# Attention heads as 128-row tiles with spread bias rows, a two-pass norm in the gated mixer, and finer waits at last rows

## What was changed

- Gated mixer: the value half's norm becomes two VectorE passes for each token tile, (v - mean) * gain, then times the root plus bias, in four slots from one weight tile earlier. GpSimd's two passes go. The spatial products wait for the seventh wide tile's reading instead of the eighth's.
- Last rows: `end_rows` of the gated mixer and of the latent attention is entered with one turned pair fewer; the last pair is waited for ahead of the chunks that use it.
- Latent attention: the rotary keys lie in two tiles of 128 rows, one for each side, the other side zero, so the product with the rotary part has 128 rows instead of 64. The query's root moves from the mask step into the exponential's scale; mask and maximum become one VectorE instruction for each token tile.
- Forgetting attention: a head's queries and keys are 128-row tiles. 64 rows hold the head, 32 rows of the query tile a selector row (keys' side: the negated cumulative gates), 32 rows the cumulative gates (keys' side: the selector). One product gives q k + c_q - c_k. The cumulative gates are turned as 128 rows (four copies of 8 columns among 32), copied to SBUF and spread over the heads by four VectorE instructions; the selector rows come by DMA. Queries and keys are turned into separate banks for two heads' pairs at a time and copied side by side, three times by ScalarE and once by VectorE. The bias product goes, and the exponential's table is loaded ahead of the heads.
- The scratch of the squares becomes one float32 row of 1024, which also holds retention's turned queries and keys.

```diff
-    sel = np.zeros((8, 8, P))
-    out["c_sel"] = sel.reshape(8, 8 * P)
+    sel = np.zeros((32, 8, 2 * P))
+    out["c_sel"] = sel
...
-        sq_out = sb("sq_out", [P, TT, D], mybir.dt.bfloat16)
+        sq_out = sb("sq_out", [P, D])
...
-        krt = view(896, S)
+        krt2 = view(12800, 2, S)
...
-        turned = view(o, 8, S)
+        qpad = view(o, 8, S)
+        kpad = fg[:].rearrange("p t (c n) -> p (t c) n", c=4)
+        rqk_t = sq_out[:].rearrange("p (c n) -> p c n", c=4)
...
-        FOX_TURN_BANK = (0, 1, 6, 7)
+        FOX_TURN_BANK = ((0, 1), (6, 7))
...
+            def selectors(pad, base):
+                for e in range(2):
+                    at_ = base[e]
+                    sp.dma_start(pad[at_:at_ + 32, e::2, :], a["c_sel"][:, e::2, :]).then_inc(sem("sel_in"), 16)
+
+            selectors(qpad, (64, 0))
+            mix2_tiles(4, 7)
+
+            sp.wait_ge(*sums("foxk", 1))
+            selectors(kpad, (96, 32))
+            mix2_tiles(7, 8)
...
-                if name == "ln":
-                    pool.wait_ge(sem("ln_in"), 64)
-                    for t in range(TT):
-
-                        pool.wait_ge(sem("v_normed"), t + 1)
-                        step(nc.gpsimd.tensor_tensor(v_sb[:, t, :], v_sb[:, t, :], ln_g, ALU.mult))
-                        nc.gpsimd.tensor_tensor(v_sb[:, t, :], v_sb[:, t, :], ln_b, ALU.add
-                                                ).then_inc(sem("v_ready"), 1)
...
-            nc.scalar.copy(krt, ps[:, 7, 0:S]).then_inc(sem("krt_ready"), 1)
+            for e in range(2):
+                own = slice(64 * e, 64 * e + 64)
+                nc.scalar.copy(krt2[own, e, :], ps[own, 7, 0:S]).then_inc(sem("krt_ready"), 1)
...
+            def fox_turned(pair, qk, pad):
+
+                act.wait_ge(sem("fqk_full"), 2 * pair + qk + 1)
+                for e in range(2):
+                    own = slice(64 * e, 64 * e + 64)
+                    ins = nc.scalar.activation(pad[own, 4 * pair + e:4 * pair + e + 3:2, :],
+                                               ps[own, FOX_TURN_BANK[pair][qk], :].rearrange("p (r n) -> p r n", r=2),
+                                               ACT.Copy, scale=gqk[own, qk:qk + 1])
+                ins.then_inc(sem("fqk_by_act"), 1)
...
-            fox_turned(0)
-            fox_turned(1)
+            fox_turned(0, 0, qpad)
+            fox_turned(0, 1, kpad)
+            nc.scalar.activation(st("table"), half_neg[:, 0:1], ACT.Exp)
             highs(RET_O[0:2])
             mix2_half(6, 0)
-            fox_turned(2)
-            fox_turned(3)
+            fox_turned(1, 0, qpad)
...
-                    dve.wait_ge(*rooted("ln"))
-                if V_TILES <= k < V_TILES + TT:
-                    t = k - V_TILES
-                    nc.vector.tensor_scalar(v_sb[:, t, :], v_sb[:, t, :], mv[:, t, 0:1], st("r_ln")[:, t:t + 1],
-                                            ALU.subtract, ALU.mult).then_inc(sem("v_normed"), 1)
+                    dve.wait_ge(sem("ln_in"), 64)
+                if V_TILES - 1 <= k < V_TILES - 1 + 2 * TT:
+                    t, second = divmod(k - V_TILES + 1, 2)
+                    if not second:
+                        mark(nc.vector.scalar_tensor_tensor(out=v_sb[:, t, :], in0=v_sb[:, t, :], scalar=mv[:, t, 0:1],
+                                                            in1=ln_g, op0=ALU.subtract, op1=ALU.mult))
+                    else:
+                        dve.wait_ge(*rooted("ln"))
+                        settle()
+                        nc.vector.scalar_tensor_tensor(out=v_sb[:, t, :], in0=v_sb[:, t, :], scalar=st("r_ln")[:, t:t + 1],
+                                                       in1=ln_b, op0=ALU.mult, op1=ALU.add).then_inc(sem("v_ready"), 1)
...
+            def mask_max(kind, i, bank, dst):
+
+                mx = st(f"{kind}_mx{i % 2}", TT)
+                for t in range(TT):
+                    cut = slice(0, P) if t == 0 else slice(P, 3 * P)
+                    ins = nc.vector.tensor_tensor_reduce(out=dst[:, cut], in0=ps[:, bank, cut], in1=mask[:, cut], scale=1.0,
+                                                         scalar=NEG, op0=ALU.add, op1=ALU.max, accum_out=mx[:, t:t + 1])
+                ins.then_inc(sem(kind + "_masked"), 1)
+                dve.wait_ge(sem(kind + "_masked"), i + 1)
+                return mx
...
-            nc.vector.tensor_scalar(ncumt, ps[0:8, 3, 0:S], -1.0, None, ALU.mult).then_inc(sem("ncumt_ready"), 1)
+            nc.vector.tensor_copy(cumt, ps[:, 3, 0:S]).then_inc(sem("cumt_read"), 1)
+
+            def spread(e):
+                nk, nq = (slice(64, 96), slice(96, 128)) if e == 0 else (slice(0, 32), slice(32, 64))
+                nc.vector.tensor_scalar(kpad[nk, e::2, :], cumt[nk, :].unsqueeze(1).to_broadcast([32, 4, S]),
+                                        -1.0, None, ALU.mult).then_inc(sem("bias_ready"), 1)
+                nc.vector.tensor_copy(qpad[nq, e::2, :], cumt[nq, :].unsqueeze(1).to_broadcast([32, 4, S])
+                                      ).then_inc(sem("bias_ready"), 1)
+
+            dve.wait_ge(sem("cumt_read"), 1)
+            spread(0)
             decayed(2)
             decayed(3)
+            spread(1)
...
             for i in range(H):
                 fox_masked(i)
+                if i == 0:
+                    dve.wait_ge(sem("gqk_in"), 64)
+                    dve.wait_ge(sem("fqk_full"), 4)
+                    for e in range(2):
+                        side = slice(64 * e, 64 * e + 64)
+                        ins = nc.vector.tensor_scalar(kpad[side, 4 + e:7 + e:2, :],
+                                                      ps[side, FOX_TURN_BANK[1][1], :].rearrange("p (r n) -> p r n", r=2),
+                                                      gqk[side, 1:2], None, ALU.mult)
+                    ins.then_inc(sem("fk_by_dve"), 1)
...
                             if t == 0 and half == 0:
                                 made(slots[c], take(slots[c]))
+                                if turned:
+                                    pe.wait_ge(sem("kt_ready"), turned)
...
-            pe.wait_ge(sem("wide_read"), 2 + 8)
+            pe.wait_ge(sem("wide_read"), 2 + 7)
...
-            pe.wait_ge(sem("kt_ready"), kt_base + GROUPS // 2)
+            pe.wait_ge(sem("kt_ready"), kt_base + GROUPS // 2 - 1)
             count("kt_ready", GROUPS // 2)
-            end_rows(W_OUT, GROUPS, 2)
+            end_rows(W_OUT, GROUPS, 2, kt_base + GROUPS // 2)
...
-                    ins = nc.tensor.matmul(dst, qrt[e:e + ROPE, i // 2, q], krt[e:e + ROPE, keys], start=False, stop=True)
+                    ins = nc.tensor.matmul(dst, qrt[:, i // 2, q], krt2[:, i % 2, keys], start=False, stop=True)
...
-            pe.wait_ge(sem("kt_ready"), count("kt_ready", H // 2))
-            end_rows(WO, H, 5)
+            pe.wait_ge(sem("kt_ready"), count("kt_ready", H // 2) - 1)
+            end_rows(WO, H, 5, seen["kt_ready"])
...
-                ins = nc.tensor.transpose(ps[0:8, 3, t * P:(t + 1) * P], cum[:, t, :], ident[:])
+                ins = nc.tensor.transpose(ps[:, 3, t * P:(t + 1) * P], cum4[:, t, :], ident[:])
...
-                pe.wait_ge(sem("fqk_ready"), (1, 2, 4)[min(i, 2)])
-                bank, e = ps[:, i % 2, :], 64 * (i % 2)
-                q, key = turned[e:e + 64, i // 2, :], turned[e:e + 64, 4 + i // 2, :]
+                pe.wait_ge(sem("fqk_by_act"), 2 if i < 2 else 3)
+                if i == 0:
+                    pe.wait_ge(sem("bias_ready"), 4)
+                if i == 2:
+                    pe.wait_ge(sem("fk_by_dve"), 1)
+                bank = ps[:, i % 2, :]
                 for t in range(TT):
                     dst = bank[:, 0:P] if t == 0 else bank[:, P:3 * P]
-                    keys = slice(0, (t + 1) * P)
-                    nc.tensor.matmul(dst, q[:, t * P:(t + 1) * P], key[:, keys], start=True, stop=False)
-
-                    ins = nc.tensor.matmul(dst, sel[:, i, :], ncumt[:, keys], start=False, stop=True)
+                    ins = nc.tensor.matmul(dst, qpad[:, i, t * P:(t + 1) * P], kpad[:, i, 0:(t + 1) * P], start=True, stop=True)
```

More of the change, by code:

```diff
@@ L179, in build @@
         upto, ones = hid[:, 0, 0:P], hid[:, 0, P:2 * P]
-        sel = gpost[0:8, 0, :].rearrange("k (h q) -> k h q", h=8)
         gret = gpost[:, 1, 0:512]
@@ L186, in build @@
         bfor = sb("bfor", [P, 8])
-        logf, cum = view(o + 5888, 3, TT * 8), view(o + 5936, TT, 8)
-        ncumt = view(o + 5632, S)[0:8]
+        logf, cum4 = view(o + 5888, 3, TT * 8), view(o + 5632, TT, P)
+        cumt = cum4.rearrange("p t n -> p (t n)")
         def extra(k):
@@ L511, in _ @@
             sp.dma_start(gret, a["g_ret_norm_2"][0].partition_broadcast(P)).then_inc(sem("gret_in"), 16)
-            sp.dma_start(sel, a["c_sel"].rearrange("k (h q) -> k h q", h=8)).then_inc(sem("sel_in"), 16)
-            mix2_tiles(4, 8)
+            def selectors(pad, base):
[7 more added lines that the diff above has]
```

(83 more changed lines are left out.)

## What the kernel has to compute

```python
# gated mixer (first layer)
z = gelu(n @ w_in); u, v = split(z, 2)            # halves of 2048
v = layer_norm(v, ln_g, ln_b)
sv = einsum('gtc,bncgd->bntgd', w_s * causal, v) + b_s
m = (u * sv) @ w_out

# latent attention (second layer): 8 heads, 128 plain + 64 rotary columns
q = (rms_norm(n @ w_dq, q_norm_g) @ w_uq)
sc = (q_nope @ k_nope.T + q_rope @ k_rope.T) * 192 ** -0.5
p = softmax(where(k_idx <= q_idx, sc, -1e30)); m = (p @ v) @ w_o

# last block: retention (4 heads of 64), and forgetting attention (8 heads of 64)
q_f, k_f = rmsnorm(q_f, g_fox_q), rmsnorm(k_f, g_fox_k)
c = cumsum(log_sigmoid(f_f + b_forget))           # by token and head
s = q_f @ k_f.T / 8 + c[queries] - c[keys]
o_f = softmax(where(causal, s, -inf)) @ v_f
```

## Baseline

| | before |
|---|---|
| median of three runs | 1442.67 us (1441.01 to 1445.43) |
| the profiled execution | 1443.44 us, span 1441.7 us |
| granted TensorE clock, mean | 0.989 |
| TensorE products, busy | 1399.6 us, 97% of the span |
| VectorE busy | 871.5 us, 60% |
| ScalarE busy | 774.5 us, 54% |
| GpSimd busy | 62.6 us, 4% |
| share of the chain that ended last | TensorE 93%, VectorE 4%, ScalarE 2% |

### One profiled run, no edit

One profiled execution on the slowest core, in us unless ns is written; L12 is line 12 of the kernel. 1 busy time (PEld: TensorE's weight loads), 2 busy tenths in 40 slices (PEclk: granted clock), 3 DMA queues, 4 the chain that ended last, 5 costly groups with the idle time before them and its releaser, 6 DMA issues.

```text
span 1441.7 us, 19377 instructions
## 1 busy us (share of the span) xinstructions
PE 1399.6 (97%) x6460; PEld 1147.4 (80%) x6460; DVE 871.5 (60%) x1332; ACT 774.5 (54%) x1250; POOL 62.6 (4%) x80
## 2 busy tenths in 40 slices
PE   7999999989999998999998999999999999999999
PEld 5888878767888887888887678888877778888887
DVE  6655555856755556655555666555566655675554
ACT  6555556534655545555555456555566555565552
POOL 0000010500000001000001000000001000000000
PEclk9999999999999999999999899999999999999999
DMA  8766626555666654666552156656545552566661
GB/s 269 231 204 211 212 78 226 170 175 161 205 197 201 187 167 130 204 202 191 188 172 78 59 175 198 205 181 193 156 139 156 166 169 93 176 220 191 193 190 50
DMA packets 197344, 251.14 MB, mean 174 GB/s; under 512 B 17734, under 2 KB 136100, under 8 KB 197292
## 3 DMA queue, kind: packets, MB, share of 16 engines
q1 hardware_dynamic: 197168, 250.45, 55.3%
q10 hardware_dynamic: 124, 0.03, 0.0%
HBM read 249.37 MB, written 1.05 MB: 174 GB/s over the span
## 4 chain that ended last, share of the span: by engine, by line
PE 93%; DVE 4%; ACT 2%; issue 1%; DMA 0%; SPq 0%; ACTq 0%; DVEq 0%
PE ps L1827 29%; PE ps L1829 28%; PE ps L1828 28%; DVE wlo L1166 2%; PE ps L1853 2%; PE ps L1951 2%; PE ps L2419 1%; PE ps L2421 1%; ACT whi L588 1%; PE ps L2261 1%; PE ps L2102 0%; PE ps L2260 0%; DVE h L1278 0%; DVE fg L1270 0%; DVE ktlo L1288 0%
## 5 line engine op out<-in xcount | busy, mean ns | idle before, releaser
L1166 DVE SCALAR_TENSOR_TENSOR wlo<-raw,gcol,whi 128x512 fp32r<-128x512 f32 (+1 forms) x600 | 437.0, 775 | 280.2 <-ACT whi L588 278.8
L1827 PE MATMUL ps<-whi,kthi 128*128 128x512 f32 (+2 forms) x1384 | 553.3, 400 | 21.8 <-DVE wlo L1166 12.1
L1829 PE MATMUL ps<-whi,ktlo 128*128 128x512 f32 (+2 forms) x1384 | 542.2, 392 | 0.0
L1828 PE MATMUL ps<-wlo,kthi 128*128 128x512 f32 (+2 forms) x1384 | 541.6, 391 | 0.0
L588 ACT ACTIVATE whi<-raw,gcol 128x512 fp32r<-128x512 f32 (+1 forms) x600 | 398.0, 714 | 241.1 <-PE ps L1829 230.7
L1827 PEld LDWEIGHTS ps<-whi,kthi 128*128 128x128 f32 x1384 | 264.0, 191 | 79.7 <-DVE wlo L1166 11.0
L1829 PEld LDWEIGHTS ps<-whi,ktlo 128*128 128x128 f32 x1384 | 263.8, 191 | 55.2
L1828 PEld LDWEIGHTS ps<-wlo,kthi 128*128 128x128 f32 x1384 | 264.5, 191 | 50.3
L1174 DVE TENSOR_TENSOR wlo<-raw,whi 128x1024 fp32r<-128x1024 f32 x140 | 170.0, 1224 | 112.3 <-ACT whi L592 112.0
L592 ACT CAST whi<-raw 128x1024 fp32r<-128x1024 f32 x140 | 145.5, 1051 | 143.9 <-PE ps L1829 137.1
L1827 PE MATMUL ps<-whi,hthi 128*128 128x512 f32 x400 | 156.1, 390 | 0.0
(11 more groups left out here) (227 smaller groups left out, 846.2 us busy)
## 6 DMA issues: line engine op xcount, KB each, us to landing
raw<-in_ffn_w_gate SPq DMA_DIRECT2D x176, 256.0 KB, 2.9
raw<-in_ffn_w_up SPq DMA_DIRECT2D x176, 256.0 KB, 3.1
raw<-in_ffn_w_down SPq DMA_DIRECT2D x160, 256.0 KB, 3.3
raw<-in_w_in SPq DMA_DIRECT2D x80, 256.0 KB, 3.4
raw<-in_gmlp_w_in SPq DMA_DIRECT2D x64, 256.0 KB, 3.1
raw<-in_w_gate SPq DMA_DIRECT2D x44, 256.0 KB, 2.9
raw<-in_w_up SPq DMA_DIRECT2D x44, 256.0 KB, 3.1
raw<-in_w_down SPq DMA_DIRECT2D x40, 256.0 KB, 3.3
```

Of the source, the lines that this page charges most:

```text
L1166: ins = nc.vector.scalar_tensor_tensor(out=wlo[:, s, cut], in0=raw[:, s, cut], scalar=gcol[:, k:k + 1], in1=f32(whi[:, s, cut]), op0=ALU.m ...
L1827: nc.tensor.matmul(dst, lhs[0], rhs[0], start=first, stop=False)
L1828: nc.tensor.matmul(dst, lhs[0], rhs[1], start=False, stop=False)
L1829: return nc.tensor.matmul(dst, lhs[1], rhs[0], start=False, stop=last)
```

## Measured

Run time went down by 2.4%.

The kernel after takes 1407.67 us (median of 4 runs, 1405.6 to 1410.46), against 1443.97 us before in the same session: ratio 0.9756, 95% interval 0.9736 to 0.9775. That is 36.3 us less, nearly twice the 19.3 us of the sum, and outside the range of 1417 to 1433 us.

What follows compares the result with a forecast made beforehand. TensorE, busy 97% of the span, was taken to bound the kernel. The terms 6.8 + 1.4 + 2.8 + 8.3 summed to 19.3 us saved, nearly all expected: 1424 us, range 1417 to 1433.

Steps and rivals of the forecast that it cites:

- residuals behind GpSimd: Gated mixer: TensorE waits 6.8 us for VectorE's weight residuals, slowed during GpSimd's gain and bias; all 6.8 us come off.
- The two-input VectorE passes: Gated mixer: four passes at about 2.2 us replace two of 1.3; one per weight tile fits beside eight residuals.
- Spatial products without the wait for the last gelu: Gated mixer: spatial products no longer wait for the last tile's gelu, saving 1.4 us.
- Finer waits at the last rows: Rows ending two mixers: the 1.4 us wait for the last turned pair hides behind two finished pairs, saving 2.8 us.
- 8.3 us for the removed product: Forget-gate attention: bias products of 0.41 and 0.62 us a head go, 8.3 us over eight heads.
- leaving the remaining products at their length: Forget-gate attention: padding a head's tile to 128 rows does not alter the time of the remaining products.
- should change nothing by itself: Latent attention: padding the rope rows gains nothing by itself.
- The strongest opposite named: Late mask-and-maximum or half-side copies with table load: TensorE waits 3.5 us in eight heads, about 1451 us; slower 0.03.

## Afterwards

### Why the prediction was right in its direction and wrong in its size

The measured gain is 36.3 us (1443.97 to 1407.67 us), where 19.3 were forecast. Its largest part is TensorE's own time in the two attentions: where all products have 128 rows, instead of short ones among full ones, TensorE no longer pays 0.15 to 0.2 us at each change of the row count, and the forgetting attention has one product where it had two. With a head's product taken apart again into 64 and 32 rows the kernel took 1417.44 us, 9.8 more; with the latent attention's rotary product alone back at 64 rows it took 1413.95 us, 6.3 more. Taking GpSimd out of the gated mixer, alone, gained 9.0 us.

- Gated mixer, residuals behind GpSimd: right. 6.8 us were taken off; with only the norm moved the old kernel took 1434.80 us, 9.0 us less: the waits, about 1 us from the clock, and somewhat more. The cause named was right: four unread GpSimd passes, which no instruction waited for until much later, cost 16.8 us, and each VectorE residual that met one took 5.0 us instead of 0.74. The two-input VectorE passes of 2.35 us fitted beside the residuals, as estimated.
- Spatial products without the wait for the last gelu, 1.4 us: wrong. That wait went, and the next one, for VectorE's first mixing step, grew from 1.0 to 2.6 us.
- Finer waits at the last rows, 2.8 us: right by the traces. The waits of 1.4 and 1.7 us for the last turned pair are absent after; they were not tried alone, and in the latent attention an earlier wait for VectorE's low parts grew from 0.7 to 1.5 us.
- Forgetting attention, 8.3 us for the removed product "leaving the remaining products at their length": this step failed. The remaining product also got shorter, because before, 64 rows, 8 rows and the 128 rows around them changed places five times a head. By the chain a head with its turn fell from 2.55 to 1.04 us, 12.1 us for eight. Of these 1.51 us a head about 0.9 are the five changes and 0.6 the removed product itself, which the forecast had at 1.03. 2 us of the 12.1 are given back, since TensorE, being quicker, now waits 3.5 us for weight residuals and 0.3 us for the outputs' division, where 1.8 us were waited before. The stage gained 11.2 us with 1.7 us from the clock.
- Latent attention, padding "should change nothing by itself": this step failed outright, by the same mechanism. With the rotary product alone put back to 64 rows the kernel took 1413.95 us, 6.3 us more; with the padding alone added to the old kernel it took 1435.95 us, 7.5 us less, of which the clock carries 3 to 4. The profile of before already held the evidence: the same products of 128 and 256 columns take 0.22 and 0.43 us for a pair of passes between products of like rows, and 0.41 and 0.63 us where the row count changes.
- The clock was left out of the sum, a term put at nothing without a reason. The launches of the kernel before had a mean granted clock of 0.989 (23 of them, 0.986 to 0.995), those after 0.995 to 0.999, mean 0.997. A straight line through the 23 launches of before gives 0.97 us for each 0.001 (1447.08 us at 0.987, 1436.13 us at 0.995), so 0.008 is worth about 8 us. In the profiled execution before, TensorE fell to 1.2 GHz seven times before the last microseconds, 30.7 us in all: five times within 2 us behind a wait of 1.3 to 4.0 us (before the spatial products, behind the rotary keys' turn, in the latent attention), and twice, ahead of the retention and at the end of the forgetting attention, with no wait over 0.3 us in the 38 us ahead; after, once, for 3.4 us.

The sum as it came out: 9.0 for the norm, 9.8 for the forgetting attention, 6.3 for the latent one, and by the traces alone 3.1 for the finer waits, together 28 us. The rest, 8 us, is about what the clock would give; but the single-part runs hold some 2.5 us of it already, so that 2 to 3 us, within the scatter of the launches, have no account.

What raised the clock stays open. No part alone did: the norm alone left it at 0.990, the padding alone brought 0.993. In both these traces, which keep the old forgetting attention, the clock fell three times within 80 us of that stage (mean 0.94 there) with TensorE busy for 79.9 us of them; in none of the five traces with the new tiles did it fall there. That points at the old form of this stage, but no run changed that stage alone in the kernel before. Nor did 64-row products bring it down: with the rotary product put back to 64 rows that attention ran at full clock, and the mean was 0.9955; with the products of 64 and 32 rows it was 0.997. The old mask and maximum on VectorE were not tried apart.

The strongest opposite named, late softmax steps on VectorE and ScalarE, did not come: in the latent attention the largest wait for probabilities was 1.5 us before and 1.4 after. The fused mask and maximum takes 0.42 us for 256 columns where mask and maximum took 0.48 and 0.41.

### What to carry to other kernels

Price a small product by the distance between starts in the chain, and compare it with the same shape elsewhere in the same trace: where a pass is longer than its twin, look at the row counts of its neighbours, and pad or merge so that the count doesn't change. Where VectorE seems slow beside GpSimd, look at single instructions: if each takes as long as a GpSimd pass, the pass must go, or be moved off the stretch. When TensorE is busy nearly throughout, count a mean clock below 1 as time that a change may give back, and put it into the range.

### What was not expected of the hardware

- Two TensorE products in a row with different numbers of rows (128 with 64, 64 with 8 or 32) cost 0.15 to 0.2 us at each change; two 64-row products in a row, on the same rows, cost nothing extra (0.22 us for 128 columns, as with 128 rows).
- Two heads on opposite halves of the rows run side by side. The retention of the kernel before makes its first two heads' scores in one go, one head on rows 0 to 63 and the other on rows 64 to 127:

```profile
1108.19 0.64 PE ps L2355 x4
1108.83 0.22 PE ps L2356 x4
```

  The eight passes take 0.86 us; one head alone, four passes, takes 0.63 + 0.22 = 0.85 us elsewhere in the same trace. Pairing heads in this way was not tried in the two attentions. The Trainium skill, page "TensorE: Matmul & The Clock Gate", Part 3, section "The mechanism", says that a weight load overlaps a running product only when the row groups differ (a paragraph earlier it also allows a load into the background weight buffer). The two retention heads agree. The "only" the traces do not bear out: among 128-row products a load starts 0.11 us ahead of its product, while the product before is running, and the passes are the shortest. Nor are other rows enough: the products of 64 and 32 rows lay on different rows and still cost 0.2 us a change. The Trainium skill, the same page, section "Why this matters for your kernels", gives a single product of 32 rows the time of one of 128. No run here has 32-row products behind one another; 64-row products in a row agree, but among other row counts a 32-row product of 128 columns takes 0.41 us instead of 0.22.
- A VectorE residual of 0.74 us takes 5.0 us when it meets a GpSimd pass of 4.8 us, one residual to each pass.
- The kernel before varied by 11 us from launch to launch with its mean clock, 1436.13 us at 0.995 and 1447.08 us at 0.987, and in its trace fell to the half clock twice with no wait of TensorE over 0.3 us in the 38 us ahead.
